# Sample states loaded, decayed and updated at other places, evictions and scans in another order, FFN weights issued one by one in a hybrid decoder layer

**Profiler page.** How to read it: one execution, slowest core, us unless ns; L and a number is a source line. 1 busy time by engine, 2 the same in 40 slices (tenths; PEclk the granted TensorE clock), 3 DMA queues, 4 the chain that set the end, 5 groups by cost and what they waited for, 6 DMA issues and landing times.

```text
span 925.7 us, 13219 instructions; the slowest of 8 cores (914.2 to 925.7 us)
## 1 busy us (share of the span) xinstructions
PE 801.7 (87%) x4360; PEld 377.5 (41%) x4360; DVE 517.3 (56%) x808; ACT 323.2 (35%) x557; POOL 255.8 (28%) x335
## 2 busy tenths in 40 slices
PE   0678795977689697899999889999999999999993
PEld 0334343533235243444444344444444444444441
DVE  6597779796684636495355356422222226556563
ACT  1457473633634522553542351312112111111111
POOL 4413532353121431312133211211100004343433
PEclk9999699889888898999999999999999999999997
DMA  7997532407328736733545662599964152333211
GB/s 208 183 196 146 142 137 91 112 27 158 93 74 193 152 66 135 149 95 74 122 87 120 144 136 92 172 184 182 181 99 78 24 183 100 95 105 97 89 69 46
DMA packets 50626, 111.85 MB, mean 121 GB/s; under 512 B 7472, under 2 KB 25600, under 8 KB 50048
## 3 DMA queue, kind: packets, MB, share of 16 engines
q0 software_dynamic: 11744, 40.60, 27.8%
q1 hardware_dynamic: 33488, 65.56, 22.6%
q10 hardware_dynamic: 5328, 4.85, 1.6%
HBM read 119.05 MB, written 32.61 MB: 164 GB/s over the span
## 4 chain that ended last, share of the span: by engine, by line
PE 64%; DVE 13%; issue 7%; ACT 7%; DMA 6%; SPq 1%; POOL 1%; DVEq 0%; ACTq 0%; POOLq 0%
PE ps L928 31%; PE ps L1105 17%; PE ps L794 5%; PE ps L767 4%; PE ps L762 3%; DVE s_U L1601 2%; DMA h_d<-s_Rr 1%; DVE s_X L1542 1%; PE ps L777 1%; DMA gla_s<-s_hTf 1%; DMA g_d<-s_gst 1%; DMA s_hTf<-sg 1%; DVE s_bst L1510 1%; ACT s_hTf L1317 1%; DVE s_hTf L1762 1%
## 5 line engine op out<-in xcount | busy, mean ns | idle before, releaser
L928 PE MATMUL ps<-s_hT,s_wgu 128*128 128x512 bf16 (+1 forms) x1760 | 326.4, 342 | 19.2 <-DMA s_wgu<-wgu 5.7
L928 PEld LDWEIGHTS ps<-s_hT,s_wgu 128*128 128x128 bf16 x1760 | 146.8, 98 | 190.0 <-issue 32.6
L1105 PE MATMUL ps<-s_wd,s_gT 128*128 128x512 bf16 (+1 forms) x748 | 161.8, 379 | 1.5 <-DVE s_gT L1747 1.5
L1340 ACT ACTIVATE s_stmp<-ps 128x512 f32<-128x512 f32 (+1 forms) x110 | 56.7, 516 | 182.1 <-PE ps L928 119.8
L762 PE MATMUL ps<-s_hT,s_win 128*128 128x512 bf16 (+3 forms) x488 | 105.2, 370 | 10.6 <-DVE s_hT L1523 3.5
L1747 DVE TENSOR_TENSOR s_gT<-s_stmp,ps 128x512 bf16<-128x512 f32 (+1 forms) x73 | 38.8, 532 | 132.6 <-PE ps L928 119.6
L1105 PEld LDWEIGHTS ps<-s_wd,s_gT 128*128 128x128 bf16 (+1 forms) x748 | 72.6, 97 | 90.4 <-issue 2.5
L620 POOL DMA_DIRECT2D s_wgu<-wgu x52 | 29.3, 564 | 239.2 <-PE ps L928 163.5
L1484 ACT ACTIVATE s_dres<-s_dres,s_rs 128x512 f32<-128x512 f32 (+1 forms) x34 | 25.9, 809 | 142.1 <-POOL s_rs L740 142.1
L1747 DVE TENSOR_TENSOR s_gst<-s_stmp,ps 128x512 bf16<-128x512 f32 x37 | 25.3, 685 | 89.5 <-ACT s_stmp L1340 38.5
L762 PEld LDWEIGHTS ps<-s_hT,s_win 128*128 128x128 bf16 (+1 forms) x488 | 43.1, 101 | 65.8 <-issue 26.9
(11 more groups left out here) (163 smaller groups left out, 1003.5 us busy)
## 6 DMA issues: line engine op xcount, KB each, us to landing
s_wgu<-wgu POOLq DMA_DIRECT2D x52, 512.0 KB, 7.0
h_d<-s_Rr SPq DMA_DIRECT2D x17, 512.0 KB, 5.6
s_dres<-h_d SPq DMA_DIRECT2D x16, 512.0 KB, 3.7
y_p<-s_dres SPq DMA_DIRECT2D x32, 256.0 KB, 2.2
...
```

The lines of the kernel that those rows point to most:

```text
L928: m = e.matmul(ps[:, b, 0:N], lhsT=wgu[:, x, g, k, :], rhs=hT[:, k, c0:c0 + N], start=(k == 0), stop=(k == 7))
L1105: t = e.matmul(ps[0:P, b, :], lhsT=gT[:, f, c0:c0 + P], rhs=wd[:, f, 512 * half:512 * half + 512], start=(f == 0), stop=(f == NF - 1))
L1340: e.activation(out=stmp[:, 0:N], in_=ps[:, M.bank("gu", f, t, 0), 0:N], func=AF.Silu).then_inc(*up("act_done", "ev", "gu", f, t, 0))
```

**Starting point.**

| | us |
|---|---|
| median of 3 runs (lowest to highest) | 928.83 (928.21 to 929.6) |
| the profiled execution | 927.38 |
| span of its slowest core, 7 | 925.7 |
| spans of cores 0 to 7 | 914.2, 917.7, 916.1, 924.0, 918.1, 925.2, 918.2, 925.7 |
| TensorE busy in the span of core 7 | 801.7 (87%) |
| VectorE, ScalarE, GpSimd busy | 517.3, 323.2, 255.8 |
| chain that ended last: TensorE, VectorE, ScalarE, DMA | 64%, 13%, 7%, 6% |

**Computes.**

```python
hp = layer_norm(concat([meta, x_prompt]))            # and hs = layer_norm(x_sample)
p = h @ w_in                                         # x-branch, gate, q, k, v, output gate, rank-16 forget gate
# RG-LRU: width-4 conv, gates from block-diagonal matmuls, scan over time, * gelu(gate)
u = conv4(x_lru); a = exp(-8 * sigmoid(r(u)) * softplus(-lam))
h_t = a_t * h_(t-1) + sqrt(1 - a_t**2) * sigmoid(i(u)) * u_t
# gated linear attention, 4 heads, state S (64 x 128 per head)
S_new = exp(b_last) * S + k^T v ;  o = masked(q k^T) v + q S
y_gla = o * rsqrt(mean(o*o) + eps) * gn_g * silu(g_gla)
h = layer_norm(alpha * h + concat(y_lru, y_gla) @ w_out)
h = layer_norm(alpha * h + (silu(h @ wg) * (h @ wu)) @ wd)
```

**Patch.** It does the following:
- `on_act`: from tile 5 of layer 0 on, and for all tiles of layer 1, `evT` is on ScalarE.
- `aev` goes from VectorE to ScalarE, ahead of `xl(n, 0)`; `zexp` gets a wait on the constants for it.
- SP issues all four loads of the second pair behind `load_vb(1, 0)`.
- `samp_decay` goes from the end of the first and second iteration to ahead of the first `gelu`; several `cast`s and `evT`s on ScalarE change places with it.
- `samp_kv` of the first half goes to the start of the iteration, of the second half to behind `qk(n, 1)`.
- The scans of channel blocks 3 and 4 go behind `mask`, `osg` and `rsum` of the second chunk, one of them further behind `mix`; two layer norms of layer 1 go later.
- On GpSimd the y factor of chunk 1 goes ahead of `hlast`, others shift against the `rstd`s, and the weight loads 7 to 14 of the third iteration stand at other places, seven of eight by themselves.

```diff
     def on_act(L, t):
-        return (t if L == 0 else UIX[t]) % 2 == 0
+        return L == 1 or t >= 5 or t % 2 == 0
...
-    LOADAT = {(2, "start"): (0, 1), (2, "r0"): (2,), (2, "r1"): (3, 4, 5), (2, "x1"): (6,), (2, "hl"): (7, 8), (2, "y0"): (9, 10),
-              (2, "y1"): (11, 12), (2, "y2"): (13, 14), (2, "y3"): (15, 16),
+    LOADAT = {(2, "start"): (0, 1), (2, "r0"): (2,), (2, "r1"): (3, 4, 5), (2, "x1"): (6, 7), (2, "hl"): (8,), (2, "y0"): (9,),
+              (2, "r2"): (10,), (2, "y1"): (11,), (2, "r3"): (12,), (2, "y2"): (13,), (2, "r4"): (14,), (2, "y3"): (15, 16),
...
         load_vb(1, 0)
+        load_S(1, 0)
+        load_S(1, 1)
         spill_h(11)
         load_x(13)
-        load_S(1, 0)
         spill_h1(1)
         load_r(4)
-        load_S(1, 1)
         spill_h(12)
...
             xmul(n, 2)
             xmul(n, 3)
+            load_at(n, "hl")
+            ytk(4 * n)
+            load_at(n, "y0")
             for c in range(4):
                 hlast(n, c)
             if n == 3:
                 M.same(("osm", "hl"), ("hl", 3, 3))
-            load_at(n, "hl")
-            ytk(4 * n)
-            load_at(n, "y0")
             if nx:
                 rstd(0, t_of(n + 1, 2))
+            load_at(n, "r2")
+            ytk(4 * n + 1)
             if n >= 1:
                 rstd(1, p + 2)
-            ytk(4 * n + 1)
             load_at(n, "y1")
             if nx:
                 rstd(0, t_of(n + 1, 3))
+            load_at(n, "r3")
             ytk(4 * n + 2)
             load_at(n, "y2")
             if n >= 1:
                 rstd(1, p + 3)
+            load_at(n, "r4")
             ytk(4 * n + 3)
...
+        def aev(n):
+            w.wait_ge(*at("mm", "a", n))
+            if n >= 1:
+                w.wait_ge(*at("mm", "z", n - 1, 1))
+            e.activation(out=aT[:, 32:544], in_=ps[32:48, M.bank("a", n), :], func=AF.Copy).then_inc(
+                *up("act_done", "ev", "a", n))
...
             w.wait_ge(*at("mm", "z", n, hp))
+            w.wait_ge(*at("dvh"))
...
+            aev(n)
             xl(n, 0)
...
+            vev(4 * n)
             if nx:
                 cast(0, t_of(n + 1, 0))
-            vev(4 * n)
...
                     if n >= 1:
                         evA(1, p)
-                        cast(1, p + 1)
+                if (i, n) in ((2, 1), (1, 2), (1, 3)):
+                    cast(1, p + 1)
+                if i == 3 and nx:
+                    cast(0, t_of(n + 1, 2))
+            if n < 2:
+                samp_decay(n)
             if n >= 1:
                 cast(1, p + 2)
+            if n >= 1:
+                evA(1, p + 1)
             gelu(n, 0)
             square(4 * n + 3)
             fill(n, "gg0")
-            if n >= 1:
-                evA(1, p + 1)
-            if nx:
-                cast(0, t_of(n + 1, 2))
             gelu(n, 1)
...
-            if n < 2:
-                samp_decay(n)
...
-            aev(n)
             if n >= 2:
                 fin(1, p - 1)
+            if n in (1, 2):
+                samp_kv(n - 1, 0)
...
             cums(n, 1)
-            if n in (1, 2):
-                samp_kv(n - 1, 0)
...
             qk(n, 1)
+            if n in (1, 2):
+                samp_kv(n - 1, 1)
...
             igate(n, 1)
-            if n in (1, 2):
-                samp_kv(n - 1, 1)
...
-                if i == 0:
-                    lscan(n, 2)
-                    lscan(n, 3)
-                else:
+                if i >= 1:
                     osg(g - 1)
                     rsum(g - 1)
-                if i == 1 and n >= 1:
-                    fin(1, p + 1)
+                if i == 1:
+                    lscan(n, 2)
+                    if n >= 2:
+                        fin(1, p + 1)
...
                         mix(p + 2)
+                    lscan(n, 3)
                 if i == 2:
                     if nx:
                         fin(0, t_of(n + 1, 2))
                     ytev(g - 2)
-                    if n >= 1:
-                        fin(1, p + 2)
+                    if n == 1:
+                        fin(1, p + 1)
                 if i == 3:
...
                     ytev(g - 2)
+                    if n >= 1:
+                        fin(1, p + 2)
```

12 lines of the change are left out of this document (4 added, 8 removed).

**Estimate beforehand.** TensorE's work plus its waits, all before 590 us, was taken to set the end. Stage terms -0.5, -3.5, -0.5, -10.3 and -9.2 sum to -24.0 us, giving 904.8 us against the median of 928.83; range 894 to 917.

**After the run.** The kernel now needs 1.6% less time.

| | us |
|---|---|
| before, median of 4 runs | 928.52 |
| the changed kernel, three runs | 910.58, 912.3, 916.07 |
| ratio, with its 95% interval | 0.9838 (0.9803 to 0.9874) |
| the profiled execution | 910.58 |
| spans of cores 0 to 7 in it | 903.8, 908.7, 905.9, 900.2, 901.0, 898.4, 900.2, 907.8 |

A fourth run (1020.96) had the four cores of one die at a granted clock of 0.80 to 0.82, against 0.95 on the others, and such executions, with any over 1.5% above the fastest of their kernel, are left out of every figure here. The sign and the range held; the gain was forecast 9 us too large against the first measurement and 5 against the second.

A forecast was written before the change was run, and what follows sets the result against it.

The forecast's parts named there:

- First iteration: First iteration: mask sooner but scans return before the next mask, decay ahead of the GELU; -0.5 us, bounds +2.5 and -2.5.
- Head of the second: Second iteration's start: conv input copied sooner, state update in VectorE's idle time, q and k earlier; -3.5 us, bounds -2 and -5.
- Tail of the second: Second iteration's end: y factor wait goes, but decay and cast precede the GELU; -0.5 us net, bounds +3 and -6.
- the GELU is back near its old place: Second iteration's tail: ScalarE's queue returns the GELU near its table load's 208.72, so only transposes behind it gain.
- Head of the third: Third iteration's start: waits -10.58, late tile eviction +1.8, clock -1.5; -10.3 us, bounds -6 and -14.
- Rest of the third: Third iteration after its head: weight wait -5.66, bank wait -2.6, clock -3.4, late single loads +2.5; -9.2 us, bounds +1 and -14.
- at 354.91 it waits 5.00 us for banks that VectorE frees after two layer norms: Rest of the third iteration: moving the second of these norms back was to gain 2.6 us of TensorE's wait.
- Rival 4: Third iteration: weights issued singly behind scans make the last four late by 2.5 us each; 915 us, chance 0.07.
- VectorE is full: Norms only postponed; gains of the first two iterations and of the third's multiplies lost; 914 us, chance 0.14.
- Scan beside y factor: First three iterations: scans meet GpSimd's powers and take 2.40 instead of 1.25 us each; 911 us, chance 0.08.
- Tail fully relieved: Second iteration's tail gains its 6 us if decay fits between squares, and no weight is late; 896.8 us, chance 0.14.
- Slower: Second iteration's tail: the pair's load lands after ScalarE reaches the decay, so GELU, squares and banks wait; 934 us, chance 0.04.

The follow-up runs named there:

- e9: The changed kernel with the last two scans of the first two iterations ahead of the second chunk's mask again; ratio 0.9816 to the kernel before.
- e5: The changed kernel, first iteration's decay on ScalarE in halves, one behind the square and transposed tile, one behind the last GELU; ratio 0.9766 to the kernel before.
- e2: The changed kernel with both heads of the first pair's sample state loaded together, early on SyncE; ratio 0.9787 to the kernel before.
- e6: The changed kernel with both of VectorE's state updates back at the places of the kernel before; ratio 0.9851 to the kernel before.
- e8: The changed kernel, second iteration's decay alone moved, in halves behind transposed tile and last GELU, cast left ahead of the first GELU; ratio 0.9791 to the kernel before.
- e3: The changed kernel, in the second iteration the waiting cast behind two GELUs and the square, decay in halves behind cast and last GELU; ratio 0.9792 to the kernel before.
- e7: The changed kernel with the whole weight-load table of the kernel before, loads in pairs again; ratio 0.9805 to the kernel before.
- e10: The changed kernel with every second transposed tile evicted by VectorE again; ratio 0.9895 to the kernel before.
- e11: The changed kernel with weight loads 11 to 14 earlier, decay halves behind GELUs in both iterations, second iteration's cast behind the second GELU; 901.4 us, ratio 0.9699.

**Why the prediction was right or wrong.**

**What bounds the kernel** was read rightly: from the fourth iteration on nothing moved (349.6 to 349.4), all differences lie in the stages with TensorE's waits. The total came inside the range partly by luck: the head of the third iteration gave 4.0 us more than forecast and so hid part of the 11.6 us missing in three others.

**First iteration**, forecast -0.5, measured +2.9. The step on the scans, "so most of it is given back", held: e9 puts their move within 1 us. The failed step is the decay: it stands in the text as what "holds the squares on which the last tile's layer norm waits", with half of its length as a bound, and then has next to no share in the -0.5. Its place costs 3.0 us (e5 against e2), and its load comes on top on the cores where it is late, which no term had: 0.31 to 3.31 us of waiting on six cores of the first profile.

**Head of the second**, forecast -3.5, measured -3.5; e6 gives 2.2 of it to the update. The exactness is luck: the forecast was all waits, and the windows give 2.2 to waits and 1.3 to the clock.

**Tail of the second**, forecast -0.5, measured +2.1, inside the bounds, but by another cause. I wrote that "the GELU is back near its old place"; it came 8 us later than its old time, and later than the 210 that I had set as a sign of being wrong. I had named the cast and its norm "one chunk later on VectorE", and then added only the decay's 4.80 us to ScalarE's queue, not the moment at which that norm is done. e8 shows that the decay's place makes no difference while the cast stands there, and e3 that moving the cast as well gives 3.2 us. On core 7 TensorE's idle time in the stage even fell, 12.43 to 11.89 us, and its busy time rose from 56.49 to 60.74; but that is one core's clock (0.85 before, where five other cores had 0.82). Over the eight cores idle time grew by 1.0 us and busy time by 1.2.

**Head of the third**, forecast -10.3, measured -14.3, at the bound of -14. The load's wait went as forecast. The term that was mis-sized is the clock: 1.5 us in the sum, priced on one group of 24 matmuls, but on core 7 the stage's 149 matmuls took 35.36 us before and 30.92 after, at a granted clock of 1.00, so 4.4, and over the eight cores 4.8. The idle time went by 11.3 us on core 7 (13.63 to 2.31) where I had 8.8, but over the eight cores by 9.5, nearly the forecast. The update's move, 2.6 us of the tail and this stage together by e6, has no term of its own here; I had priced it in the second iteration only. As tail and head trade time (last section), their sum is the fairer comparison: forecast -10.8, measured -12.2.

**Rest of the third**, forecast -9.2, measured -3.6, the largest miss. The wait at 322.24 went, as forecast, but not every wait for weights near 300: it is 1.92 us on core 7 and 3.0 on cores 0 and 1. The step that failed is the next one, "at 354.91 it waits 5.00 us for banks that VectorE frees after two layer norms": it was a wait for two things. Load 11 was issued at 345.98 before,

```profile
345.98 0.65 POOL L620 DMA_DIRECT2D s_wgu<-wgu  x1
```

and on core 3 the same wait is put down to it:

```profile
355.54 4.64 PE L928 MATMUL ps<-s_hT,s_wgu 128*128 128x512 bf16 x14 [4.39 <-DMA s_wgu<-wgu]
```

TensorE now came 17.2 us sooner (349.91 to 332.68, the rows' starts less their waits), and the load, which stands behind the second y factor in both lists, 14.1 us (345.98 to 331.85), so the wait grew from 5.00 to 7.51 us. From the load's issue to TensorE's start it was 8.93 us before and 8.34 after. By the second figure the weights were there at 354.3 before, so by my estimate moving the norm back could gain 0.6 us of the 5.00, not 2.6. The slow clock came with the wait (6.47 us for 16 matmuls). On seven of eight cores the wait is 6.4 to 8.4 us. Over the eight cores the stage's idle time fell by only 0.8 us where my terms for waits and late loads had 5.8; busy time fell by 2.7 where I had 3.4, so the clock's term was near. Rival 4 had the right kind of thing (a late weight load) for the wrong reason: its cause was single issue, which helped (e7).

**Evictions**, forecast at nothing in the fourth iteration and at little elsewhere. Taking them back costs 9.4 us of mean span (e10), half of what the whole change gives: with the GELU later, VectorE's eviction in the tail stands behind a wait for the square as well, which my terms never asked.

**Rivals.** *VectorE is full* gave 914, the nearest figure to the measured one, but not its mechanism: VectorE is busy 56.01 us of 72.63 in the tail after and 56.76 of 68.92 before, and e3 shortened the stage without taking work from it. *Scan beside y factor* did not happen: the scan at 93.44 took 1.24 us beside GpSimd's instruction. *Tail fully relieved* did not happen: the decay did not fit between squares, and a weight load was late; e11, which mends both, has a tail of 66.9 us. *Slower* did not happen: no core waits for the second pair's load.

**A page against the row.** The scan beside GpSimd ran undisturbed, and the loser was GpSimd: its `s_rms` instruction at 93.59, begun 0.15 us behind that scan, took 1.08 us and ended with it,

```profile
93.59 1.08 POOL L655 TENSOR_SCALAR s_rms<-s_ssq 128x4 f32<-128x4 f32 x1 [2.50 <-DVE s_osm L1672]
```

where before it took 0.20 beside VectorE's statistics:

```profile
97.19 0.20 POOL L655 TENSOR_SCALAR s_rms<-s_ssq 128x4 f32<-128x4 f32 x1 [2.22 <-DVE s_ssq L1722]
```

The Trainium skill (SBUF — State Buffer, section "Who interferes with whom") has the shared port pair as an exclusive lock, so either side can be the one that is held. By that rule, with which this row agrees, my rival had the price on the wrong engine.
